# First mixer of a two-layer diffusion backbone on eight cores: where the last convolution column, the roots, some slab loads and the first key store are placed

### What does this kernel compute?

```python
def trunk(x, cond, prm, past):                  # DEPTH = 2 layers, D_MODEL = 1024, D_FF = 2816
    ...
    for l in range(DEPTH):
        ...
        x = x + 0.5 * mod[:, 2][:, None, :] * swiglu(hh, ffn1_gate[l], ffn1_up[l], ffn1_down[l])
        hh = modulate(rms_norm(x, g[1]), mod[:, 3], mod[:, 4])
        if l % 2 == 0:
            y, new = mix_ab(hh, ...)            # the first mixer
        else:
            y = fourier_mix(hh, prm['w_out_c'][l // 2])
        x = x + mod[:, 5][:, None, :] * y
        ...
        x = x + 0.5 * mod[:, 8][:, None, :] * swiglu(hh, ffn2_gate[l], ffn2_up[l], ffn2_down[l])

def mix_ab(h, w_in, q_g, k_g, rpb, conv_w, conv_b, w_r, b_r, w_i, b_i, lam, w_out, past):
    q, k, v, xb, gb = jnp.split(h @ w_in, ...)  # five parts of 512 columns
    q = rms_norm(q.reshape(bsz, t, NA_HEADS, HEAD_DIM), q_g) * (HEAD_DIM ** -0.5)
    k = rms_norm(k.reshape(bsz, t, NA_HEADS, HEAD_DIM), k_g)   # also an output: new_cache_k
    ...
    o = context_attention(q, k, v)              # or neighbourhood_attention with the cache
    y_b, hl_f, hl_b = rglru_bidir(xb, gb, ...)
    return jnp.concatenate([o.reshape(bsz, t, NA_WIDTH), y_b], axis=-1) @ w_out, new

def rglru_bidir(xb, gb, conv_w, conv_b, w_r, b_r, w_i, b_i, lam, h0_fwd, h0_bwd):
    xc = depthwise_conv_centred(xb, conv_w, conv_b)   # four taps along the positions
    ...                                         # per direction:
    r = jax.nn.sigmoid(block_diag_linear(xc, w_r, b_r))
    i = jax.nn.sigmoid(block_diag_linear(xc, w_i, b_i))
    log_a = LRU_C * r * jax.nn.log_sigmoid(lam)
    a = jnp.exp(log_a)
    u = jnp.sqrt(-jnp.expm1(2.0 * log_a)) * (i * xc)   # the root
    ...                                         # linear scan h = a h + u, forward and backward
    return (h_f + h_b) * jax.nn.gelu(gb), hl_f, hl_b
```

### What was edited?

- The convolution of group 3 moves from GpSimd to VectorE, as a new function conv_last in four steps inside the first half of the attention, with fused multiply-add operations and a semaphore of its own. GpSimd keeps group 2.
- On GpSimd's list, the loads of the slabs are placed elsewhere: QK1 behind the square of unit 2, the slab ("a", 0, 11) ahead of the convolution of group 2, and the bias table 2 and the slab ("a", 0, 14) directly behind it. The square of unit 7 goes to VectorE.
- The roots 4 to 7 leave the place ahead of the second half of the attention and are done inside it, after item 31. The exponentials 6 and 7 come after the reciprocal root of unit 5.
- The projection of unit 6 moves from ahead of the second half into it, at item 30; those of unit 7 are issued in two pieces and not four, and the fillers behind them move by one or more items.
- On SyncE's list the store of unit 0's keys comes ahead of the last two value stores.
- VectorE's list in the second half is reordered.

```diff
--- before.py
+++ after.py
@@ -86,7 +86,7 @@
 GATE_PP = [0, 2, 0, 1, 0, 1, 0, 1, 2, 0, 1, 0, 1, 0, 1, 0]
 GELU_N = (2, 4, 5, 6)
 
-CONV0, CONV1 = (0, 7, 14, 25), (7, 14, 25, 36)
+CONV0, CONV1 = (0, 7, 14), (7, 14, 25)
 
 V_PS = (4, 5, 4, 5, 0, 1, 0, 1)
 
@@ -96,12 +96,14 @@
         8: [("xb", 2, 0, 0, 4)], 9: [("xb", 2, 0, 4, 8)], 10: [("xb", 2, 1, 0, 4)], 11: [("xb", 2, 1, 4, 8)],
         14: [("xb", 3, 0, 0, 4)], 15: [("xb", 3, 0, 4, 8)], 16: [("xb", 3, 1, 0, 4)], 17: [("xb", 3, 1, 4, 8)],
         20: [("q", 4, 0, 4)], 21: [("q", 4, 4, 8)], 22: [("k", 4, 0, 4)], 23: [("k", 4, 4, 8)], 26: [("ss", 4)],
-        29: [("ss", 6)], 31: [("q", 7, 0, 4)], 32: [("q", 7, 4, 8)], 33: [("k", 7, 0, 4)], 34: [("k", 7, 4, 8)],
-        37: [("ss", 7)], 43: [("ada", 3)], 46: [("ada", 4)], 49: [("ada", 5)]}
+        30: [("q", 6, 0, 8), ("k", 6, 0, 8)], 33: [("ss", 6)],
+        35: [("q", 7, 0, 8)], 36: [("k", 7, 0, 8)], 38: [("ss", 7)], 44: [("ada", 3)], 47: [("ada", 4)], 50: [("ada", 5)]}
 
 ADA_PS = {(0, 11): 4, (0, 14): 5}
 
-NORMS_AT = {3: 2, 7: 3, 30: 6, 38: 7}
+ROOTS_AT = {3: 0, J_END[1] + 3: 4}
+
+NORMS_AT = {3: 2, 7: 3, 34: 6, 39: 7}
 
 
 def ffn_uses(fi):
@@ -331,7 +333,7 @@
     s_qe, s_qsq, s_qrs, s_qw, s_kc, s_nk = (sem("qk_f32"), sem("qk_sq"), sem("qk_rs"), sem("qk_norm"), sem("k_bf16"),
                                             [sem("nk_out0"), sem("nk_out1")])
 
-    s_c0, s_xf, s_cv, s_gl, s_sig, s_xa, s_sqt = sem("conv_tap"), sem("xb_f32"), sem("conv"), sem("gelu"), sem("sigm"), sem("exp_a"), sem("sqrt")
+    s_c0, s_xf, s_cv, s_cl, s_gl, s_sig, s_xa, s_sqt = sem("conv_tap"), sem("xb_f32"), sem("conv"), sem("conv_last"), sem("gelu"), sem("sigm"), sem("exp_a"), sem("sqrt")
     s_ui, s_aa, s_us, s_mk, s_sc, s_st, s_hs, s_yb = (sem("i_xc"), sem("a_a"), sem("u_s"), sem("a_cut"), sem("scan"),
                                                       sem("states"), sem("h_sum"), sem("yb"))
     s_nst = sem("nst_out")
@@ -547,7 +549,10 @@
 
             jd, ti = m // 2, m % 2
             j, d = jd // 2, jd % 2
-            q.wait_ge(s_cv, CONV1[j])
+            if j == 3:
+                q.wait_ge(s_cl, 8)
+            else:
+                q.wait_ge(s_cv, CONV1[j])
             q.wait_ge(s_bd, 16)
             if m == 0:
                 q.wait_ge(s_cv, CONV1[0])
@@ -700,8 +705,6 @@
             gates(15)
             ada(*ADA_MIX[2])
             qk_ss(5)
-            qk(6, 0)
-            qk(6, 1)
             attention(J_END[1], J_END[3])
             q.wait_ge(s_aob, 16)
             q.wait_ge(s_yb, 4)
@@ -930,8 +933,8 @@
                     quotient(ITEMS[n - 2][0])
                 if n in NORMS_AT:
                     qk_rs(NORMS_AT[n])
-                if n == 3:
-                    for jd in range(4):
+                if n in ROOTS_AT:
+                    for jd in range(ROOTS_AT[n], ROOTS_AT[n] + 4):
                         root(jd)
             quotient(ITEMS[n1 - 1][0])
 
@@ -961,11 +964,11 @@
                 gelu2(j)
             for m in range(8, 16):
                 sigmoid(m)
-            for jd in range(4, 8):
-                exp_a(jd)
+            exp_a(4)
+            exp_a(5)
             qk_rs(5)
-            for jd in range(4, 8):
-                root(jd)
+            exp_a(6)
+            exp_a(7)
             attention(J_END[1], J_END[3])
             q.wait_ge(s_yb, 4)
             out_proj(0)
@@ -1207,6 +1210,30 @@
                 q.wait_ge(s_cv, n + 7)
                 e.tensor_copy(out=XCB[j], in_=xc).then_inc(s_cv, 1)
 
+        def conv_last(step):
+
+            xf, xc = T2[1], XC[1]
+            xs, cs = xf.rearrange("p (s t) -> p s t", s=4), xc.rearrange("p (s t) -> p s t", s=4)
+            if step == 0:
+                q.wait_ge(s_xf, 2)
+                q.wait_ge(s_ui, 4)
+                ts(xc, xf, par("conv_w", 7), par("conv_b", 3), ALU.mult, ALU.add).then_inc(s_cl, 1)
+            if step == 1:
+                q.wait_ge(s_cl, 1)
+                stt(cs[:, :, 1:256], xs[:, :, 0:255], par("conv_w", 3), cs[:, :, 1:256], ALU.mult, ALU.add).then_inc(s_cl, 1)
+                stt(cs[:, 1:4, 0:1], xs[:, 0:3, 255:256], wm(0, 3), cs[:, 1:4, 0:1], ALU.mult, ALU.add).then_inc(s_cl, 1)
+            if step == 2:
+                q.wait_ge(s_cl, 3)
+                stt(cs[:, :, 0:255], xs[:, :, 1:256], par("conv_w", 11), cs[:, :, 0:255], ALU.mult, ALU.add).then_inc(s_cl, 1)
+                stt(cs[:, 0:3, 255:256], xs[:, 1:4, 0:1], wm(2, 3), cs[:, 0:3, 255:256], ALU.mult, ALU.add).then_inc(s_cl, 1)
+            if step == 3:
+                q.wait_ge(s_cl, 5)
+                stt(cs[:, :, 0:254], xs[:, :, 2:256], par("conv_w", 15), cs[:, :, 0:254], ALU.mult, ALU.add).then_inc(s_cl, 1)
+                stt(cs[:, 0:3, 254:256], xs[:, 1:4, 0:2], wm(3, 3), cs[:, 0:3, 254:256], ALU.mult, ALU.add).then_inc(s_cl, 1)
+                q.wait_ge(s_cl, 7)
+                q.wait_ge(s_bdm, 8)
+                e.tensor_copy(out=XCB[1], in_=xc).then_inc(s_cl, 1)
+
         def xb_f32(j):
             q.wait_ge(s_xbm, 2 * j + 2)
             q.wait_ge(s_us, j - 1)
@@ -1228,7 +1255,10 @@
                 q.wait_ge(s_vz, 4)
             if jd in (4, 5):
                 q.wait_ge(s_us, jd - 3)
-                q.wait_ge(s_cv, CONV1[jd - 2])
+                if jd == 4:
+                    q.wait_ge(s_cv, CONV1[2])
+                else:
+                    q.wait_ge(s_cl, 8)
             if jd in (6, 7):
                 q.wait_ge(s_ui, 2 * jd - 6)
             tt_(T2[jd], A_[jd % 4], A_[jd % 4], ALU.mult).then_inc(s_aa, 1)
@@ -1348,10 +1378,14 @@
             xb_f32(3)
             mixed(1)
             divided(5)
+            conv_last(0)
+            conv_last(1)
             qk_f32(4)
             qk_sq(4)
             divided(6)
+            conv_last(2)
             divided(7)
+            conv_last(3)
 
             qk(4)
             i_xc(4)
@@ -1364,19 +1398,20 @@
             for jd in range(4, 8):
                 a_a(jd)
             qk(5)
+
             qk_f32(6)
-
             u_s(4)
             u_s(5)
+            divided(8)
+            u_s(6)
             scan(4)
             qk(6)
-            divided(8)
+            u_s(7)
+            divided(9)
             scan(5)
-            u_s(6)
             qk_f32(7)
-            divided(9)
+            qk_sq(7)
             mixed(2)
-            u_s(7)
             qk(7)
             divided(10)
             scan(6)
@@ -1523,24 +1558,20 @@
         load(("in", "S1"))
         qk_sq(0)
         qk_sq(1)
-        v_bf16(4)
-        v_bf16(5)
+        for tt in range(4, 8):
+            v_bf16(tt)
+        qk_sq(2)
         load(("in", "QK1"))
-        v_bf16(6)
-        v_bf16(7)
-        qk_sq(2)
         qk_sq(3)
         load(("bt", 1))
+        load(("a", 0, 11))
         conv(2)
-        load(("a", 0, 11))
-        conv(3)
         load(("bt", 2))
         load(("a", 0, 14))
         qk_sq(5)
         load(("bt", 3))
         load(("a", 0, 15))
         qk_sq(6)
-        qk_sq(7)
         for use in (("a", 0, 12), ("a", 0, 13), ("out", 0, 0), ("out", 0, 1)):
             load(use)
         ffn(1)
@@ -1558,12 +1589,17 @@
         e.dma_start(out=SB2[:], in_=sb2_d).then_inc(s_sb2, 16)
         q.wait_ge(s_ring[SLOT["f", 0, 0]], FULL["f", 0, 0])
         e.dma_start(out=X[:, 1], in_=xin[1]).then_inc(s_x[1], 16)
+        def keys_out(u):
+            q.wait_ge(s_qw, 2 * u + 2)
+            e.dma_start(out=nk_o[:, u // 2, tk(u % 2)], in_=QF[u % 2][:, 512:1024]).then_inc(s_nk[u % 2], 16)
+
         for tt in range(8):
+            if tt == 6:
+                keys_out(0)
             q.wait_ge(s_vf, tt + 1)
             e.dma_start(out=nv_o[tt], in_=VF[tt]).then_inc(s_nv[0 if tt < 4 else tt // 2 - 1], 16)
-        for u in range(8):
-            q.wait_ge(s_qw, 2 * u + 2)
-            e.dma_start(out=nk_o[:, u // 2, tk(u % 2)], in_=QF[u % 2][:, 512:1024]).then_inc(s_nk[u % 2], 16)
+        for u in range(1, 8):
+            keys_out(u)
         q.wait_ge(s_st, 8)
         e.dma_start(out=nst_o, in_=ST[:].rearrange("p d s j -> p (d s j)")).then_inc(s_nst, 16)
         q.wait_ge(s_aob, 16)
```

### What did one profiled run look like?

One profiled execution on the slowest core, in us unless ns is written; L12 is line 12 of the kernel. 1 busy time (PEld: TensorE's weight loads), 2 busy tenths in 40 slices (PEclk: granted clock), 3 DMA queues, 4 the chain that ended last, 5 costly groups with the idle time before them and its releaser, 6 DMA issues.

```text
span 1352.3 us, 17451 instructions; the slowest of 8 cores (1341.0 to 1352.3 us)
## 1 busy us (share of the span) xinstructions
PE 1217.7 (90%) x6414; PEld 563.6 (42%) x6414; DVE 552.3 (41%) x830; ACT 422.0 (31%) x602; POOL 142.2 (11%) x183
## 2 busy tenths in 40 slices
PE   0596999998787488999899999999998999999999
PEld 0242444443343144444344444444444544444444
DVE  0232421235684463554353544435454253432111
ACT  2351111136676675611111232111133254111100
POOL 1200000002229300011000001100000000100000
PEclk9898999999889689999999999999998999999999
DMA  9899745505311738379994306998514413994011
GB/s 180 176 166 168 119 89 94 106 1 105 86 36 39 125 68 152 63 108 172 172 165 87 61 1 95 170 174 158 105 32 138 81 27 59 164 174 91 12 59 55
DMA packets 27939, 139.75 MB, mean 103 GB/s; under 512 B 5072, under 2 KB 5328, under 8 KB 15952
## 3 DMA queue, kind: packets, MB, share of 16 engines
q0 software_dynamic: 22096, 121.12, 52.5%
q1 hardware_dynamic: 5760, 17.52, 3.7%
HBM read 251.33 MB, written 8.40 MB: 192 GB/s over the span
## 4 chain that ended last, share of the span: by engine, by line
PE 79%; DMA 9%; ACT 4%; POOL 4%; issue 3%; DVE 2%; ACTq 0%; DVEq 0%; POOLq 0%; SPq 0%
PE pp L374 42%; PE pp L449 22%; DMA RING<-wgu 4%; DMA RING<-wada 4%; PE pp L473 4%; PE pp L727 2%; POOL HID L1502 1%; ACT SCR L789 1%; PE pp L613 1%; ACT H L789 1%; PE pp L596 1%; POOL WD L1507 1%; PE pp L404 1%; PE pp L599 1%; PE pp L515 1%
## 5 line engine op out<-in xcount | busy, mean ns | idle before, releaser
L374 PE MATMUL pp<-H,RING 128*128 128x512 bf16 x2880 | 634.8, 382 | 34.5 <-DMA RING<-wgu 18.5
L374 PEld LDWEIGHTS pp<-H,RING 128*128 128x128 bf16 x2880 | 281.7, 98 | 379.1 <-issue 50.0
L789 ACT ACTIVATE SCR<-pp 128x512 f32<-128x512 f32 (+2 forms) x230 | 154.4, 673 | 523.7 <-PE pp L374 484.7
L449 PE MATMUL pp<-HID,WD 128*128 128x512 bf16 x1408 | 306.3, 379 | 0.0
L1025 DVE TENSOR_TENSOR HID<-SCR,pp 128x512 bf16<-128x512 f32 x176 | 121.0, 687 | 362.7 <-PE pp L374 362.0
L449 PEld LDWEIGHTS pp<-HID,WD 128*128 128x128 bf16 x1408 | 137.1, 98 | 164.3
L1028 DVE SCALAR_TENSOR_TENSOR X<-pp,COEF,X 128x512 f32<-128x512 f32 x96 | 72.1, 751 | 221.1 <-PE pp L449 191.9
L789 ACT ACTIVATE SCR<-X 128x512 bf16<-128x512 f32 (+1 forms) x96 | 58.8, 626 | 223.6 <-DVE X L1028 192.6
L1028 DVE SCALAR_TENSOR_TENSOR SCR<-RING,SCF,SCR 128x512 f32<-128x512 bf16 x133 | 99.6, 749 | 8.7 <-DVE SCR L1028 0.5
L1448 POOL DMA_DIRECT2D RING<-wgu x44 | 23.4, 532 | 486.1 <-PE pp L374 247.3
L1025 DVE TENSOR_TENSOR SCR<-X,SCR 128x512 f32<-128x512 f32 x96 | 62.3, 686 | 29.9 <-ACT SCR L789 29.4
(11 more groups left out here) (107 smaller groups left out, 673.8 us busy)
## 6 DMA issues: line engine op xcount, KB each, us to landing
RING<-wgu POOLq DMA_DIRECT2D x44, 1024.0 KB, 17.0
RING<-wada POOLq DMA_DIRECT2D x36, 1024.0 KB, 11.3
WD<-wdn POOLq DMA_DIRECT2D x44, 512.0 KB, 23.3
RING<-win POOLq DMA_DIRECT2D x5, 1024.0 KB, 8.9
X<-xin SPq DMA_DIRECT2D x2, 2048.0 KB, 14.2
RING<-wout POOLq DMA_DIRECT2D x4, 1024.0 KB, 10.5
yout<-X SPq DMA_DIRECT2D x16, 256.0 KB, 2.0
RING<-btab POOLq DMA_DIRECT2D x4, 896.0 KB, 9.5
```

Source lines behind the costliest of these rows:

```text
L374: ins = e.matmul(out, wv[:, k, cols], H[:, k, tk(t)], start=k == 0, stop=k == 7)
L449: ins = e.matmul(PS[4 + g % 2], WD[:, f, d * 128:(d + 1) * 128], HID[:, f, tk(t)], start=f == 0, stop=f == NF - 1)
L789: return e.activation(out=out, in_=in_, func=func, **kw)
```

### What were the times without the change?

| what | value |
|---|---|
| time before, median of 3 runs | 1355.04 us (1354.59 to 1356.51) |
| time of the profiled execution | 1354.17 us |
| its span, slowest core (core 4) | 1352.3 us |
| spans of the eight cores | 1341.0 to 1352.3 us |
| busy on the slowest core: PE | 1217.7 us, 90% |
| busy: DVE | 552.3 us, 41% |
| busy: ACT | 422.0 us, 31% |
| busy: POOL | 142.2 us, 11% |

### Faster or slower?

The edit saved 0.71% of the run time.

The changed kernel took 1346.73 us (median; 1344.49 to 1347.74), the kernel before 1355.78 us in the same comparison (1354.17 to 1357.83). The ratio is 0.9929, with a 95% interval of 0.9916 to 0.9942: by the ratio 9.6 us faster (the plain medians differ by 9.1 us), about half of what was forecast, and above the range. In a few executions of some kernels the cores of one die were granted a lower clock and took far longer; all times and ratios here are those of the other executions. The profiled execution took 1344.49 us; its slowest core, core 4 again, spans 1342.6 us.

A forecast was written before the change was run, and what follows sets the result against it. TensorE was taken to bound the kernel, except in the first mixer, where it waits behind GpSimd and transfers issued late. The terms -17 - 6 + 4.5 - 1.5 = -20 us gave 1335 us, most likely range 1328 to 1344.

The forecast's parts named there:

- The stall behind GpSimd: First mixer: TensorE's waits for group 3's convolution (7.7 us) and the slab ("a", 0, 14) (10.5 us) nearly gone, minus 17 us.
- The keys stored sooner: Unit 0's key store ends before VectorE wants the buffer, removing TensorE's following wait for the square: minus 6 us.
- The price of the second half: Second half of the first mixer's attention: unit 6's projection and the roots, now inside it, cost together plus 4.5 us.
- the forecast's half of 7 us: Four roots with two table loads interrupt the second half's exponentials for about 7 us; the projection covers half.
- The forecast's own terms, 3.5 + 3.5 - 1.3: Second half: unit 6's projection 3.5 us, uncovered half of the roots' 7 us, less a 1.28 us table load.
- The clock: Slice of the stall: granted clock is down to 0.6; a shorter stall keeps more of it, minus 1.5 us.
- The rest only shifts: The kernel outside the first mixer's stalls is bound by TensorE and should only shift.
- The rival on the slow side: VectorE's some 8 us of new first-half work and tight second-half order stretch both halves: about 1360 us; slower, chance 0.03.

### Why the prediction had the side right and the size wrong

**The main cause.** The change is two changes. What it does up to the end of the first half of the attention and to the gates behind it (the convolution of group 3 on VectorE, the placed loads, the early key store) is worth 23.7 us: that part alone, called the first-half part here, took 1331.5 us, 0.9825 of the time of the kernel before, some 1355 us (interval 0.9808 to 0.9842). What it does in the second half (the roots and the projection of unit 6 inside the attention, later fillers and reciprocal roots, VectorE's new list) costs 13.8 us: put alone into the kernel before, it took 1368.5 us (ratio 1.0102, interval 1.0085 to 1.0120). Both together gave the 9.6 us that were measured, where 20 were forecast. The forecast had the first-half part nearly right, at 24.5 us (17 + 6 + 1.5), and charged the second half 4.5 us.

**The stall behind GpSimd: right.** The forecast held that TensorE's wait of 7.7 us for the convolution of group 3 and its wait of 10.5 us for a slab that GpSimd issued only behind it would be nearly gone, with 1 us left, for 17 us. Both are gone from the changed kernel's trace, whose load of that slab is issued 21.1 us sooner (about 15 were forecast), and the stretch that holds them fell from 36.1 to 18.7 us on the median core, 17.4 us. Of that, 2.6 us came back before the second half started (9.5 to 12.1 us): the slab had been the last to arrive and had covered VectorE's work on the gates, which now stands ahead of its four squares and the keys. The first-half part alone shows nearly the same (11.8 us), so this is no cost of the second half. The convolution took 21.4 us on GpSimd (421.8 to 443.3 us) and 7.7 us as VectorE's eight operations, inside the attention. The Trainium skill, page "GPSIMD Engine Reference", section "4.1 Engine selection", puts two-input elementwise work on GpSimd at about half of VectorE's speed; here the ratio of the two convolutions is 2.8, with fused multiply-adds in place of a product and a sum apart. For one like operation the trace agrees more nearly: a sum of two 128x1023 tiles took 1.99 us on GpSimd, and two-input operations of 128x1024 took 1.23 us on VectorE, a ratio of 1.6.

**The keys stored sooner: right.** 6 us were forecast. From the first scores to the end of the first half, the median core went from 68.3 to 61.7 us, 6.6 us, with VectorE's added convolution in it. The step is seen in the traces: VectorE's copy of the next keys out of PSUM had waited 6.5 us for the store and now waits for nothing, and TensorE's longest wait for a square fell from 7.3 to 0.8 us. No run took the store, the loads or the convolution back alone, so what each is worth is read from the waits and not measured.

**The price of the second half: the step that failed.** The forecast charged 4.5 us for the projection of unit 6 and the roots inside the attention. The second half of the attention went from 56.0 to 67.5 us on the median core, 11.5 us. The largest part is the projections with their fillers and norms: added by themselves to the first-half part they stretched the second half from 56.7 to 67.6 us and the time from 1331.5 to 1344.8 us. The roots by themselves stretched it by 3.4 us, near the forecast's half of 7 us, though the time rose by 6.9 us. The projection, put at 3.5 us, was the term mis-sized: 10.9 us. Its own matmuls did take 3.6 us at full clock; TensorE was busy another 2.9 us, which goes with the lower clock, and idle 4.5 us longer. These prices don't add up: taken out of the changed kernel, the late projections, fillers and norms gave back only 2.6 us of the second half and 6.7 us of the time, as another wait came up, of 3.9 us for the square of unit 7. (The forecast's own terms, 3.5 + 3.5 - 1.3, make 5.7 us, of which its sum took 4.5; that slip is small beside it.) Two things were left out of it:

- In the kernel before, the projection filled the gap ahead of the second half, in which VectorE made squares and keys. Moved away, it left TensorE without any work there: 9.8 us of waiting ahead of the first scores, and the first matmuls behind at half clock. The same four matmuls of the scores took 1.01 us on every core of the five kernels that were profiled without the projection in the gap, and 0.60 us on every core of the five with it. On core 4 the granted clock of the first 5 us of the second half was 0.54 in the changed kernel and 1.00 in the first-half part. The gap itself hardly changed: from the last slab product to the first scores it took 12.1 us in the changed kernel with or without the projection in it, and in the first-half part 11.8 us with it and 10.9 us with the projections and norms late. So moving the projection out gained 1 us at most. Two stretches of the changed kernel's second half (length, PE busy, PEld, DVE, ACT, POOL, clock, DMA share, GB/s):

```profile
445.84:450.84 5.00, 5.00 (x30) 2.14 (x30) 0.00 (x0) 2.86 (x3) 0.00 (x0) 0.54 0.93 199
...
485.00:490.00 5.00, 4.42 (x23) 2.17 (x24) 3.69 (x5) 2.79 (x4) 0.00 (x0) 0.50 1.02 145
```

- With the projection came later fillers, and with those a later unit sum and reciprocal root of unit 7. The first scores of the last head pair then waited 3.9 us for its keys, and ran at half clock again (485 to 490 us above). All five kernels with the late fillers show this wait, 3.8 to 4.3 us on each core; with the fillers at their old places, in the other five, it is 0.7 us at most.

**The clock: right in the stall, wrong behind it.** A shorter stall was to keep more of the clock, for 1.5 us. The stretch of the stall does show it, with a granted clock of 1.00 where it was 0.75 (median core). But the second half's mean clock on core 4 fell from 0.91 to 0.83, and TensorE was busy 7.6 us longer there, 3.6 us of which are the projection. That leaves 4 us that go with the lower clock. The profile's durations bear out two levels, 1.2 and 2.4 GHz: in the changed kernel's second half, from a group's first start to the start of the next group, eight matmuls of 128x512 took 3.39 us (0.42 each) where they ran slow, and the sixteen of unit 6 3.45 us (0.22 each). The Trainium skill, page "TensorE: Matmul & The Clock Gate", section "Wait — 56ns, not 53.3ns?", states 426.7 and 215.7 ns for such back-to-back matmuls at either level; the trace agrees.

**The rest only shifts: not quite, and open.** From the output projection to the end the median core took 824.9 us before, 828.4 us changed and 825.0 us with the first-half part alone. Of the 3.4 us between the last two, 1.3 us lie ahead of the next FFN and 1.8 us in its gate and up matmuls. A part is seen as slow matmuls at the start of that FFN, in the changed kernel (there on all eight cores, 3.34 to 3.46 us) and in the kernel before (1.89 us on seven of eight):

```profile
549.20 3.35 PE L376 MATMUL pp<-H,RING 128*128 128x512 bf16 x8 [2.39 <-ACT H L792]
```

```profile
560.51 1.89 PE L374 MATMUL pp<-H,RING 128*128 128x512 bf16 x8 [2.39 <-ACT H L789]
```

It goes with VectorE's new list for the second half: the five profiled kernels with that list took 826.6 to 828.4 us from the output projection to the end, the five with the old one 824.9 to 826.3 us. But single cores lie up to 5 us apart in this stretch in one profile, and no run shows how the list does it, so the cause isn't settled.

**The rival on the slow side** (VectorE overloaded in the first half, about 1360 us) did not come in the first half: its 7.7 us of new work went into idle time there. In the second half a piece of it is real, and the sum gave it no price: VectorE's new list, with the square of unit 7 on it, added alone to the first-half part took 1337.9 us against 1331.5 us, and the sum of unit 7's squares waited 3.9 us. It does not explain the changed kernel, which took 1346.6 us with the old list put back.

### What carries over to other kernels?

Work in a gap ahead of a stage is nearly free where it is, however slowly it runs (here at most 1 us for a projection of 5.6 us): before it is moved into the stage, charge its full time there, the clock that the emptied gap costs, and every consumer that moves with it. A list of fillers is a schedule of deadlines: for the last keys here, 5.6 us from sum to scores stood against one item of attention. And a change of several parts is best priced by part, since the two halves of this one were worth -23.7 and +13.8 us.

### What did the runs show of the hardware?

A switch of ScalarE's tables in the attention cost its load and nothing beside it. Changed kernel, around the roots:

```profile
451.38 1.02 ACT L792 ACTIVATE SCR<-pp 128x1024 bf16<-128x1024 f32 x1 [0.35 <-PE pp L604]
452.42 1.28 ACT L792 ACT_TABLE_LOAD   x1
453.72 1.15 ACT L792 ACTIVATE WD<-WD,SM 128x1024 f32<-128x1024 f32 x1
```

From the end of one activation to the start of the next are 1.32 us, 1.28 of them the load. The switch back behind the roots took the same, and the mean of this kernel's 22 loads is 1283 ns. The Trainium skill, page "ScalarE: Activation LUTs", section "What ACT_TABLE_LOAD costs", gives the same 1283 ns for the load, and a drain of about 1380 ns with each switch; here no such time stands beside the load, and the measurement decides.
